# Recurrence of an RWKV-7 layer: odd heads' factors and ZU in the other partition half, K-bar products in their own bank

### Which function is being tuned?

```python
def wkv_scan(r, w, k, v, z, b, s0, reverse):
    def step(s, inp):
        r_t, w_t, k_t, v_t, z_t, b_t = inp
        sz = jnp.einsum('bhvk,bhk->bhv', s, z_t)
        s = s * w_t[:, :, None, :] + sz[..., None] * b_t[:, :, None, :] + v_t[..., None] * k_t[:, :, None, :]
        return s, jnp.einsum('bhvk,bhk->bhv', s, r_t)
    s_final, o = lax.scan(step, s0, xs, reverse=reverse)
```

### Which lines change?

In the factors TT, N and ZA of odd heads, chunk c now lies in the other half of the partitions, and ZU with its partners (slots 0 and 1 of Am) in the half 1 - c for all heads. ZU's eight products then go over four quadrants in turn, not two, into two banks. The K-bar products leave the accumulation in QMms: they go into bank 6 in two steps, KVa (ahead of ZU) and KVb (behind T0), a ScalarE copy puts them into Sh, and VectorE adds where it copied. OL writes its two terms into two banks, over four quadrants, and OS accumulates onto them. AV is split into AVe and AVo, AVo standing between X4 and OS. A has ten products per pair of heads in place of eight, with the same columns in all. POOL's Bb has more and partly half-height operations.

```diff
-ORDER_PE = ["ZU", "X0", "F1", "QMq", "T0", "QMms", "X1", "lora", "T1", "S0", "OL0", "X2", "cum", "S1", "T2", "OL1",
-            "X3", "AV", "out", "T3", "tr", "X4", "OS", "A", "T4", "Nt", "F2", "in"]
-ORDER_ACT = ["ZU", "X0", "X1", "tanh", "eW", "X2", "exps", "eT", "X3", "out", "tr", "AV", "X4", "F2"]
+ORDER_PE = ["KVa", "ZU", "X0", "F1", "QMq", "T0", "KVb", "QMms", "X1", "lora", "T1", "S0", "OL0", "X2", "cum", "S1", "T2", "OL1",
+            "X3", "AVe", "out", "T3", "tr", "X4", "AVo", "OS", "A", "T4", "Nt", "F2", "in"]
+ORDER_ACT = ["ZU", "X0", "KV", "X1", "tanh", "eW", "X2", "exps", "eT", "X3", "out", "tr", "X4", "AV", "F2"]
@@ POOL, Bb
-                    nc.gpsimd.tensor_copy(ZA[z][:, :, 0, :], eE[z].rearrange("p (h c) -> p h c", h=HH))
+                    link(nc.gpsimd.tensor_copy(kept[:, :, 0, 0, :], by_pair[:, :, 0, :]))
+                    for c in range(2):
+                        last = nc.gpsimd.tensor_copy(kept[half(1 - c), :, 1, 0, :], by_pair[half(c), :, 1, :])
+                    link(last)
...
-                    pool_tt(Am[v % 3][:, :, 0, :], btil[z]..., eT[z]..., ALU.mult)
+                    for c in range(2):
+                        last = pool_tt(Am[v % 3][half(1 - c), :, 0, :], btil[z][half(c), :]...,
+                                       eT[z][half(c), :]..., ALU.mult)
@@ PE, ZU
-                    for h in range(HH):
-                        for c in range(2):
-                            last = mm(ps[half(c), 4 * z, toks(h)], TTm[z][half(c), h, :], ZA[z][half(c), h, :, :]...)
+                    for i in range(CT):
+                        for hp, c in ((0, 0), (0, 1), (1, 0), (1, 1)):
+                            h, side = 2 * i + hp, half(c ^ hp)
+                            last = mm(ps[half(1 - c), 4 * z + hp, toks(i)], TTm[z][side, h, :], ZA[z][side, h, :, :]...)
@@ PE, new
+                elif step[:2] == "KV":
...
+                    for i in range(CT):
+                        for c in range(2):
+                            hp = c ^ (step == "KVb")
+                            h = 2 * i + hp
+                            last = mm(ps[half(hp), 6, P * c + HD * i:P * c + HD * i + HD], Kbar[z][half(c), HD * h:HD * h + HD],
+                                      vals[half(c), HD * h:HD * h + HD], start=True, stop=True)
@@ PE, QMms
-                                    if k == 0:
-                                        mm(ps[r, 4 * z + p, s_], Am[v % 3][c, h, 0, :], ZU[z][c, h, 1, :], start=True, stop=False)
-                                    else:
-                                        last = mm(ps[r, 4 * z + p, s_], Kbar[z][c, hs], vals[c, hs], start=False, stop=True)
+                        for c, hp in ((0, 0), (1, 1), (1, 0), (0, 1)):
+                            h = 2 * i + hp
+                            last = mm(ps[half(hp), 4 * z + c, 2 * P + HD * i:2 * P + HD * i + HD], Am[v % 3][half(1 - c), h, 0, :],
+                                      ZU[z][half(1 - c), h, 1, :], start=True, stop=True)
@@ PE, OL
-                        for m, values in ((1, ZU[z][:, h, 1, :]), (3, vals[:, hs])):
-                            for c in range(2):
-                                last = mm(ps[half(c), 4 * z, hs], Am[v % 3][half(c), h, m, :], values[half(c)], start=(m == 1), stop=(m == 3))
+                        for c in range(2):
+                            mm(ps[half(c), 4 * z + 1, hs], Am[v % 3][half(1 - c), h, 1, :], ZU[z][half(1 - c), h, 1, :], ...)
+                            last = mm(ps[half(c), 4 * z, hs], Am[v % 3][half(c), h, 3, :], vals[half(c), hs], ...)
@@ ScalarE, new
+                elif step == "KV":
...
+                    AC(Sh[z], ps[:, 6, 0:HW].rearrange("p (c i t) -> p c i t", c=2, i=CT), ACT.Copy).then_inc(s_rZUc, 1)
@@ VectorE, QM
-                    V.tensor_copy(Sh[z], s_).then_inc(s_rQMc, 1)
+                    dv.wait_ge(s_rZUc, 2 * v + 2)
+                    V.tensor_tensor(Sh[z], Sh[z], s_, ALU.add).then_inc(s_rQMc, 1)
```

More of the change, by code:

```diff
@@ L218 @@
 CT = HW // P
-SHIFT = dict(ZU=-1, QMq=-1, QMms=-1, QM=-1, S0=-1, S1=-1, O=-1, OL0=-1, OL1=-1, OS=-1, F0=-2, F1=-2, F1a=-2, F1b=-2, F2=-2, Fb=-2, k0b=0, out=0)
+SHIFT = dict(ZU=-1, KV=-1, KVa=-1, KVb=-1, QMq=-1, QMms=-1, QM=-1, S0=-1, S1=-1, O=-1, OL0=-1, OL1=-1, OS=-1, F0=-2, F1=-2, F1a=-2, F1b=-2, F2=-2, Fb=-2, k0b=0, out=0)
 SHIFT["in"] = 0
-SHIFT["bon"] = SHIFT["AV"] = 0
+SHIFT["bon"] = SHIFT["AV"] = SHIFT["AVe"] = SHIFT["AVo"] = 0
 SHIFT.update((f"{x}{l}", 0) for x in "XT" for l in range(LEVELS))
-ORDER_PE = ["ZU", "X0", "F1", "QMq", "T0", "QMms", "X1", "lora", "T1", "S0", "OL0", "X2", "cum", "S1", "T2", "OL1",
-            "X3", "AV", "out", "T3", "tr", "X4", "OS", "A", "T4", "Nt", "F2", "in"]
-ORDER_ACT = ["ZU", "X0", "X1", "tanh", "eW", "X2", "exps", "eT", "X3", "out", "tr", "AV", "X4", "F2"]
+ORDER_PE = ["KVa", "ZU", "X0", "F1", "QMq", "T0", "KVb", "QMms", "X1", "lora", "T1", "S0", "OL0", "X2", "cum", "S1", "T2", "OL1",
+            "X3", "AVe", "out", "T3", "tr", "X4", "AVo", "OS", "A", "T4", "Nt", "F2", "in"]
+ORDER_ACT = ["ZU", "X0", "KV", "X1", "tanh", "eW", "X2", "exps", "eT", "X3", "out", "tr", "X4", "AV", "F2"]
 ORDER_DVE = ["F0", "T0", "ks", "QM", "k0b", "bon", "T1", "S0", "b", "T2", "F1a", "S1", "til", "T3", "kk", "k0",
@@ L836, in rwkv_step @@
                     if v >= 2:
-                        pool.wait_ge(s_rZU, v - 1)
+                        pool.wait_ge(s_rZU, 2 * v - 3)
                     nc.gpsimd.tensor_copy(TTm[z], idb).then_inc(s_rT0p, 1)
@@ L842, in rwkv_step @@
                     if v >= 2:
-                        pool.wait_ge(s_rZU, v - 1)
-                    nc.gpsimd.tensor_copy(ZA[z][:, :, 0, :], eE[z].rearrange("p (h c) -> p h c", h=HH))
+                        pool.wait_ge(s_rZU, 2 * v - 3)
+                    by_pair = eE[z].rearrange("p (i a c) -> p i a c", i=CT, a=2)
+                    kept = ZA[z].rearrange("p (i a) m c -> p i a m c", a=2)
+                    link(nc.gpsimd.tensor_copy(kept[:, :, 0, 0, :], by_pair[:, :, 0, :]))
+                    for c in range(2):
+                        last = nc.gpsimd.tensor_copy(kept[half(1 - c), :, 1, 0, :], by_pair[half(c), :, 1, :])
+                    link(last)
                     if v >= 3:
                         pool.wait_ge(s_rQM, v - 2)
-                    pool_tt(Am[v % 3][:, :, 0, :], btil[z].rearrange("p (h c) -> p h c", h=HH), eT[z].rearrange("p (h c) -> p h c", h=HH), ALU.mult)
+                    for c in range(2):
+                        last = pool_tt(Am[v % 3][half(1 - c), :, 0, :], btil[z][half(c), :].rearrange("p (h c) -> p h c", h=HH),
+                                       eT[z][half(c), :].rearrange("p (h c) -> p h c", h=HH), ALU.mult)
+                    link(last)
                     pool_tt(Kbar[z], ktil[z], eT[z], ALU.mult).then_inc(s_rpl, 1)
@@ L1151, in rwkv_step @@
                     pe.wait_ge(s_rAVc, v + 1)
-                    for h in range(HH):
-                        for c in range(2):
-                            last = mm(ps[half(c), 4 * z, toks(h)], TTm[z][half(c), h, :], ZA[z][half(c), h, :, :].rearrange("p a b -> p (a b)"),
+                    for i in range(CT):
+                        for hp, c in ((0, 0), (0, 1), (1, 0), (1, 1)):
+                            h, side = 2 * i + hp, half(c ^ hp)
+                            last = mm(ps[half(1 - c), 4 * z + hp, toks(i)], TTm[z][side, h, :], ZA[z][side, h, :, :].rearrange("p a b -> p (a b)"),
                                       start=True, stop=True)
@@ L1157, in rwkv_step @@
                 elif step == "QMq":
-                    pe.wait_ge(s_rZUc, v + 1)
+                    pe.wait_ge(s_rZUc, 2 * v + 1)
                     pe.wait_ge(s_rAm, v + 1)
@@ L1163, in rwkv_step @@
                             mm(ps[half(hp), 4 * z + c, 0:2 * P].rearrange("p (m x) -> p m x", m=2)[:, :, HD * i:HD * i + HD],
-                               ZU[z][half(c), 2 * i + hp, 0, :], Am[v % 3][half(c), 2 * i + hp, 0:2, :], start=True, stop=True)
+                               ZU[z][half(1 - c), 2 * i + hp, 0, :], Am[v % 3][half(1 - c), 2 * i + hp, 0:2, :], start=True, stop=True)
+                elif step[:2] == "KV":
+                    if step == "KVa":
+                        pe.wait_ge(s_rpl, v + 1)
+                        pe.wait_ge(s_rAVc, v + 1)
+                    for i in range(CT):
[4 more added lines that the diff above has]
+                                      vals[half(c), HD * h:HD * h + HD], start=True, stop=True)
+                    if step == "KVb":
+                        last.then_inc(s_rZU, 1)
                 elif step == "QMms":
-                    pe.wait_ge(s_rZUc, v + 1)
+                    pe.wait_ge(s_rZUc, 2 * v + 1)
                     for i in range(CT):
[L1168 to L1173, removed]
-                                    if k == 0:
-                                        mm(ps[r, 4 * z + p, s_], Am[v % 3][c, h, 0, :], ZU[z][c, h, 1, :], start=True, stop=False)
```

(58 more changed lines are left out.)

### What does the profiler show before the change?

How to read it: one execution, slowest core, us unless ns; L and a number is a source line. 1 busy time by engine, 2 the same in 40 slices (tenths; PEclk the granted TensorE clock), 3 DMA queues, 4 the chain that set the end, 5 groups by cost and what they waited for, 6 DMA issues and landing times.

```text
span 2125.8 us, 41275 instructions
## 1 busy us (share of the span) xinstructions
PE 2045.0 (96%) x17678; PEld 1801.6 (85%) x17678; DVE 1203.7 (57%) x2074; ACT 737.9 (35%) x1298; POOL 233.0 (11%) x381
## 2 busy tenths in 40 slices
PE   5999999998889999998999999999999999999997
PEld 3579999876667878787999999999999998887886
DVE  2337648874758887544555555546546544445544
ACT  3232222222554554223423323323332333333333
POOL 1001000001235544100000000000000000000001
PEclk9999999999989999999999999999999999999999
DMA  9998767655010100743544444444444436434341
GB/s 364 362 346 297 270 236 279 236 212 164 2 34 8 31 4 15 269 146 105 173 163 149 154 149 149 161 141 149 168 134 150 157 120 242 134 124 133 119 139 60
DMA packets 206055, 342.85 MB, mean 161 GB/s; under 512 B 15997, under 2 KB 139699, under 8 KB 203760
## 3 DMA queue, kind: packets, MB, share of 16 engines
q1 hardware_dynamic: 194560, 301.59, 41.4%
q0 software_dynamic: 11312, 38.61, 4.9%
HBM read 332.62 MB, written 10.31 MB: 161 GB/s over the span
## 4 chain that ended last, share of the span: by engine, by line
PE 89%; DVE 4%; DMA 2%; ACT 2%; issue 2%; POOL 1%; SPq 0%; DVEq 0%; ACTq 0%; POOLq 0%
PE ps L889 25%; PE ps L891 25%; PE ps L890 25%; PE ps L928 2%; DMA ring<-in_w_mod_dram 2%; PE ps L1136 1%; PE ps L1144 1%; PE ps L1127 1%; PE ps L1261 1%; PE ps L1154 1%; PE ps L1225 0%; PE ps L1053 0%; PE ps L1067 0%; PE ps L1362 0%; PE ps L1228 0%
## 5 line engine op out<-in xcount | busy, mean ns | idle before, releaser
L1826 DVE TENSOR_TENSOR w_split<-ring,w_split 128x1024 fp32r<-128x1024 f32 (+1 forms) x392 | 476.7, 1219 | 538.3 <-ACT w_split L1478 536.8
L1478 ACT ACTIVATE w_split<-ring 128x1024 fp32r<-128x1024 f32 (+1 forms) x392 | 411.3, 1052 | 841.2 <-PE ps L891 764.1
L889 PE MATMUL ps<-h_split,w_split 128*128 128x384 f32 x1776 | 595.9, 336 | 0.4 <-DVE h_split L2281 0.4
L891 PE MATMUL ps<-h_split,w_split 128*128 128x384 f32 x1776 | 593.4, 334 | 0.0
L890 PE MATMUL ps<-h_split,w_split 128*128 128x384 f32 x1776 | 593.4, 334 | 0.0
L889 PEld LDWEIGHTS ps<-h_split,w_split 128*128 128x128 f32 x1776 | 333.3, 188 | 8.0 <-issue 8.0
L890 PEld LDWEIGHTS ps<-h_split,w_split 128*128 128x128 f32 x1776 | 333.4, 188 | 0.0
L891 PEld LDWEIGHTS ps<-h_split,w_split 128*128 128x128 f32 x1776 | 333.3, 188 | 0.0
L889 PE MATMUL ps<-w_split,h_split 128*128 128x512 f32 (+1 forms) x528 | 200.1, 379 | 0.1
L890 PE MATMUL ps<-w_split,h_split 128*128 128x512 f32 (+1 forms) x528 | 196.0, 371 | 0.0
L891 PE MATMUL ps<-w_split,h_split 128*128 128x512 f32 (+1 forms) x528 | 195.8, 371 | 0.0
(11 more groups left out here) (404 smaller groups left out, 2569.8 us busy)
## 6 DMA issues: line engine op xcount, KB each, us to landing
ring<-in_w_up_dram SPq DMA_DIRECT2D x88, 1024.0 KB, 4.9
ring<-in_w_in_dram SPq DMA_DIRECT2D x46, 1024.0 KB, 7.4
ring<-in_w_down_dram SPq DMA_DIRECT2D x44, 1024.0 KB, 5.5
ring<-in_w_mod_dram SPq DMA_DIRECT2D x64, 512.0 KB, 7.6
ring<-in_w_mod_dram SPq DMA_DIRECT2D x32, 1024.0 KB, 5.8
arena<-in_w_mod_dram POOLq DMA_DIRECT2D x32, 512.0 KB, 5.5
ring<-in_w_out_dram SPq DMA_DIRECT2D x16, 1024.0 KB, 5.5
consts<-in_w_mod_dram POOLq DMA_DIRECT2D x64, 256.0 KB, 4.5
```

What stands on the lines that cost most here:

```text
L889: mm(o_, lh, rh, start=start, stop=False)
L891: return mm(o_, ll, rh, start=False, stop=stop)
L1478: AC(wh[k % SPLITS][:, 0:width(n)], arrived(n), ACT.Copy).then_inc(s_hi, 1)
L1826: V.tensor_tensor(wl[k % SPLITS][:, 0:w], arrived(n), wh[k % SPLITS][:, 0:w].bitcast(F32), ALU.subtract).then_inc(s_lo, 1)
```

### What were the times without the change?

| | |
|---|---|
| median of 3 runs | 2124.57 us (2124.1 to 2130.07) |
| the profiled execution's span | 2125.8 us (its own time is not listed apart) |
| PE busy over the span | 2045.0 us, 96% |
| DVE, ACT, POOL busy | 1203.7, 737.9, 233.0 us |
| stretch of the recurrence | about 595 to 868 us of the span |
| PE busy, 800 to 860 us | 57.09 of 60.00 us |
| DVE, ACT, POOL busy, 800 to 860 us | 40.96, 27.71, 23.48 us |
| granted clock, 800 to 860 us | 0.97 |

### What happened to the run time?

The kernel now needs 0.67% more time.

| | before | changed |
|---|---|---|
| median | 2124.34 us (4 runs, 2123.32 to 2130.07) | 2142.38 us (4 runs, 2136.12 to 2143.68) |
| ratio to before | | 1.0067, 95% interval 1.0049 to 1.0084 |
| profiled execution, span | 2125.8 us | 2140.0 us (its own time 2141.84 us) |
| PE, DVE, ACT, POOL busy over the span | 2045.0, 1203.7, 737.9, 233.0 us | 2038.1, 1203.9, 746.4, 256.0 us |
| mean granted clock | 0.986 | 0.982 |

The changed kernel is slower by 0.67%, some 14 us (its profiled span is 14.2 us longer), although PE is busy for 7 us less. POOL is busy for 23 us more, 1.3 us for each of the 18 units.

What follows compares the result with a forecast made beforehand. The prediction took the recurrence's chain X, ScalarE copy, T, VectorE update to set each of 18 periods, not PE's other work. Added 3.6 us less 3 us saved is about nothing: 2124 us, range 2115 to 2131 us.

Steps and rivals of the forecast that it cites:

- POOL's longer Bb, whose results are used a period later: POOL's step in each period of the recurrence; claimed to lie off the path, priced at no cost.
- Everything behind the recurrence moves with it unchanged: All work after the 18 periods; claimed only to shift with the recurrence's end, with no gain or loss of its own.
- ZU loses 0.42 us: PE's ZU step, on the path: sixteen instructions over four quadrants, not two, take 0.67 us instead of 1.09 us.
- On the path it brings 0.3 to 0.4 us in the periods without F0: ZU and KVa's saving in the nine periods without F0, 3 us in all.
- In the periods with F0 it gives nothing: ZU and KVa's saving in half the periods: nothing, as VectorE works through F0 without pause and X1 waits 0.29 us.
- AVo costs 0.15 us and A's extra instructions 0.05 us in each period: PE work added on the path around A: 0.2 us in each of 18 periods, 3.6 us.
- OL, QMms and AVe save nothing: Shortened PE steps claimed off the path: X3 and X1 wait for VectorE's work, T3 for ScalarE anyway.
- The sum of PE's terms is about nothing: Whole recurrence: 3.6 us added minus 3 us removed, about nothing, giving 2124 us.
- A period is about 14.5 us: Length of each of the recurrence's 18 periods, read from the table's stretch.
- The strongest way to the other side, PE's issue sets most slots: Rival: ZU's and OL's savings kept in all periods, 11 us, 2114 us; chance of faster by over 0.3%: 0.27.

### Why was the prediction wrong?

The prediction was 2124 us, within 2115 to 2131; the changed kernel took 2142.38 us, 0.67% more than before. The main cause is not on PE. It is two side effects of the change on the helper engines:

1. **ScalarE's queue at the end of the recurrence, 7 to 8 us.** The change adds a ScalarE copy of the K-bar products (KV) in each period. In the last one it stands behind a split of output weights (a ScalarE conversion that must wait for a load). The load is issued behind the last QMms and takes 5.0 us; VectorE waited 5.56 us for the copy. With that copy alone moved ahead of the split, the kernel's ratio to the kernel before went from 1.0067 to 1.0028, and its profiled span from 2140.0 to 2133.1 us.
2. **POOL's Bb, 6 to 7 us.** Cut into half-height and half-width operations, it takes 1.3 us longer per unit. With whole-height operations put back alone the ratio went from 1.0067 to 1.0039 and the span to 2132.7 us; with the cut alone put into the kernel before, that kernel's ratio was 1.0023.

With both put right the ratio was 1.0000 (0.9991 to 1.0009), so these two account for the loss to within 0.1%. The kernels with whole-height operations in Bb leave the values in the half where they were before, so they show what Bb's length costs, and are no version of the change that could be used.

Point by point:

- *Steps said to lie off the path: "POOL's longer Bb, whose results are used a period later".* This is the step that failed first. The results are in time indeed, but Bb is also a place in POOL's queue. Behind it come the operations for the bonus, and once a long conversion of 3.44 us. Counted from the mark of their period they started 1.3 to 1.6 us later and ran against VectorE instructions of F0 and `b`, which are on the path. A VectorE instruction that takes 0.42 us beside an idle POOL took 2.92 us while POOL's long one ran, 1.56 us more than in the kernel before. The prediction itself said that VectorE works through F0 without a pause; it didn't ask what would newly run beside it.
- *"Everything behind the recurrence moves with it unchanged".* This is the second step that failed, and it cost as much. The KV copy on ScalarE was never priced, neither in its periods (where it fits: the quiet ones are no longer) nor in the last one, where the order of ScalarE's work differs. The change's steps were costed in a steady period only.
- *ZU loses 0.42 us.* Right: 1.09 us became 0.67. *On the path it brings 0.3 to 0.4 us in the periods without F0.* Too high: from T4 to X0, 2.23 us became 2.04. *In the periods with F0 it gives nothing.* Right: with both side effects removed, five of the seven spacings that hold an F0 are within 0.01 us of the kernel before.
- *AVo costs 0.15 us and A's extra instructions 0.05 us in each period.* Too high: from X4 to T4, 1.82 us became 1.86. AVo's products ran interleaved with those of OS in the trace, over other quadrants, and not ahead of them.
- *OL, QMms and AVe save nothing, since the next link waits for VectorE or ScalarE.* Right: X3 now shows the 0.22 us of idle that the shorter OL1 left, and with both side effects removed PE was busy 11.5 us less between 580 and 850 us without a gain in the kernel's time.
- *The sum of PE's terms is about nothing.* The time agrees, by the kernel with both side effects removed (ratio 1.0000), but in part by luck. Both terms were too large and erred to opposite sides: a quiet period is 0.15 us shorter, which is 0.19 less 0.04 us, and over all 17 spacings that kernel gains 1.8 us (247.4 against 249.2). Behind them it is 1.9 us slower, in a stretch where PE's granted clock was 0.54 and 0.61 (two windows of 6 us) and 0.88 and 0.84 before; the prediction had no term for this. Both figures are as small as the interval of the ratio, 2 us to either side.
- *A period is about 14.5 us "by the table's stretch".* That stretch gives 15.2 us for 18 periods; the spacings average 14.7 us. Nothing else in the sum rests on it.
- *The strongest way to the other side, PE's issue sets most slots.* It did not happen: the removed work became idle time.

Inside the periods the granted clock is a follower. It was 0.87 from 640 to 650 us and 0.93 and 0.90 from 690 to 710 us in the changed kernel, around PE's waits for the held VectorE, and 1.00 in all of these with Bb whole. Its part is within the 6 to 7 us of Bb and was not measured by itself. At the end it fell further. From 864 to 870 us it was 0.56 in the changed kernel, and 0.60 too with the copy moved ahead of the split; from 870 to 882 us, in and behind PE's wait for the copy, it was 0.72 and 0.71, and 1.00 with the copy moved. What this adds to the wait of 5.56 us was not measured by itself either.

### What carries over to other kernels?

Price a lengthened step of an idle engine by its whole queue and not by when its own result is needed: what stands behind it moves, and may land on a critical engine that it slows. For a new step inserted into an engine's fixed order, look also at the last period, where other work is spliced in; a wait for a load ahead of it can be a wait for the very stage that needs the step. In a pipeline whose links wait on VectorE and ScalarE, faster PE steps only pay where a link waits for PE.

### What did the runs show of the hardware that was not expected?

- A half-height operation on POOL costs as much as a whole one. From 660 to 840 us of the changed kernel a pair of 64x256 products of Bb took 1.50 to 1.60 us, and one 128x256 product of Bb in the kernel before 0.72 to 0.92 us, so that cutting one in two nearly doubled it. A pair of 64x128 copies took 0.62 to 0.83 us, and one of 128x128 0.29 us.
- POOL can hold a VectorE instruction until POOL's own has ended, and the wait shows inside the duration of VectorE's instruction, not as idle time. VectorE's instruction with two SBUF tensors grew from 0.42 to 2.92 us and ended 0.3 us after POOL's; VectorE's reductions and its operations with a PSUM input beside POOL's work kept their 0.41 us. The Trainium skill, "SBUF — State Buffer", section "Who interferes with whom", says that a VectorE instruction with two SBUF inputs contends with a GpSimd instruction that reads SBUF, and one with at most one SBUF input doesn't, outside the modes that use two ports. This case's traces agree beside POOL's 128-partition products, where a two-input instruction of 0.41 us took 0.83 us beside one of 0.80 us; beside Bb's 64x128 copies the two-input ones kept 0.42 to 0.45 us, which that rule does not tell apart. One of VectorE's TENSOR_SCALAR instructions, with a single SBUF input of 128x4, took 0.66 us in the kernel before while POOL multiplied (687.68 us) and 0.17 us elsewhere.
- Products of different quadrants interleave across steps: AVo's and OS's instructions alternate in the changed kernel's PE timeline at 0.02 to 0.06 us, though AVo stands wholly ahead of OS in the program. The Trainium skill, "TensorEngine Tiling (Array Packing)", section "Key Properties", says that tiles work independently; the trace agrees.
